# Own-token products of a hybrid transformer layer on four column quarters instead of two column halves

**Profiler page.** One profiled execution on the slowest core, in us unless ns is written; L12 is line 12 of the kernel. 1 busy time (PEld: TensorE's weight loads), 2 busy tenths in 40 slices (PEclk: granted clock), 3 DMA queues, 4 the chain that ended last, 5 costly groups with the idle time before them and its releaser, 6 DMA issues.

```text
span 354.1 us, 8810 instructions; the slowest of 8 cores (341.5 to 354.1 us)
## 1 busy us (share of the span) xinstructions
PE 326.9 (92%) x3926; PEld 248.9 (70%) x3926; DVE 140.8 (40%) x378; ACT 116.4 (33%) x250; POOL 3.9 (1%) x11
## 2 busy tenths in 40 slices
PE   0599999999999999999999997998999999999972
PEld 0488889767778776999866876877667566666630
DVE  0666729959746120012139533206202223222242
ACT  1635909021226050310262303323124332222251
POOL 0020000000010000000000000000000000000000
PEclk9998889999996998999989999989999999999997
DMA  6999999279995595750499399999669999999001
GB/s 68 310 340 324 328 337 301 118 249 305 324 344 213 153 339 225 250 226 2 134 355 345 130 305 334 333 346 389 231 233 314 316 331 344 350 341 392 34 2 30
DMA packets 16482, 91.55 MB, mean 259 GB/s; under 512 B 1981, under 2 KB 4925, under 8 KB 6461
## 3 DMA queue, kind: packets, MB, share of 16 engines
q1 hardware_dynamic: 16445, 90.99, 76.1%
HBM read 90.72 MB, written 0.26 MB: 257 GB/s over the span
## 4 chain that ended last, share of the span: by engine, by line
PE 84%; DMA 6%; DVE 5%; issue 2%; ACT 2%; SPq 0%; DVEq 0%
PE ps L705 26%; PE ps L715 13%; PE ps L632 9%; PE ps L634 8%; PE ps L633 8%; PE ps L1000 6%; DMA raw<-ws 4%; DMA xT<-xT 3%; PE ps L892 2%; PE ps L734 2%; PE ps L837 2%; PE ps L898 1%; DVE memL L1260 1%; PE ps L725 1%; PE ps L736 1%
## 5 line engine op out<-in xcount | busy, mean ns | idle before, releaser
L1260 DVE SCALAR_TENSOR_TENSOR cv<-ps,par,cv 128x64 f32<-128x64 f32 x88 | 18.9, 278 | 54.1 <-ACT cv L1034 53.7
L705 PE MATMUL ps<-raw,x2T 128*64 128x256 f32 x352 | 40.1, 380 | 0.0
L705 PE MATMUL ps<-raw,h_own 128*64 128x256 f32 x320 | 39.2, 401 | 0.0
L705 PEld LDWEIGHTS ps<-raw,x2T 128*64 128x64 f32 x352 | 25.0, 137 | 16.3 <-issue 5.0
L632 PE MATMUL ps<-hH,wH 128*128 128x512 f32 x48 | 21.5, 448 | 13.1 <-DVE hL L1260 13.1
L705 PEld LDWEIGHTS ps<-raw,h_own 128*64 128x64 f32 x320 | 23.2, 144 | 12.8 <-issue 3.0
L1034 ACT ACTIVATE cv<-ps,par 128x64 f32<-128x64 f32 x44 | 14.2, 403 | 41.6 <-PE ps L736 41.6
L1000 PE MATMUL ps<-raw,act 128*64 128x512 f32 x88 | 22.6, 637 | 2.2 <-DVE act L1253 2.2
L715 PE MATMUL ps<-raw,x2near 128*32 128x128 f32 x704 | 22.5, 282 | 0.0
L715 PEld LDWEIGHTS ps<-raw,x2near 128*32 128x32 f32 x704 | 19.4, 113 | 3.9 <-issue 3.9
L1050 ACT ACTIVATE wH<-raw 128x2048 fp32r<-128x2048 f32 x7 | 13.4, 1908 | 25.4 <-DMA raw<-ws 13.9
(11 more groups left out here) (303 smaller groups left out, 568.5 us busy)
## 6 DMA issues: line engine op xcount, KB each, us to landing
raw<-ws SPq DMA_DIRECT2D x76, 1024.0 KB, 11.7
xT<-xT SPq DMA_DIRECT2D x4, 512.0 KB, 10.3
xtok<-xw SPq DMA_DIRECT2D x1, 2048.0 KB, 19.7
vr<-ws SPq DMA_DIRECT2D x2, 1024.0 KB, 8.0
raw<-ws SPq DMA_DIRECT2D x4, 256.0 KB, 8.6
raw<-ws SPq DMA_DIRECT2D x2, 512.0 KB, 12.4
memT<-memT SPq DMA_DIRECT2D x1, 1024.0 KB, 6.8
decay<-decay SPq DMA_DIRECT2D x1, 528.0 KB, 14.6
```

Source lines behind the costliest of these rows:

```text
L705: pe.matmul(own, xo[:, kk, :], v[:, k, OB * s:OB * s + OB], start=kk == 0, stop=kk == n - 1, skip_group_check=True)
L1260: emit(dve.scalar_tensor_tensor(o, a, s, b, op0, op1), to)
```

**Timings so far.**

| what | value |
|---|---|
| time, median of 3 runs | 354.57 us (351.37 to 354.68) |
| time of the profiled execution | 355.85 us |
| its span on the slowest core (core 7) | 354.1 us |
| spans of the 8 cores | 341.5 to 354.1 us |
| mean granted TensorE clock, core 7 | 0.948 of full speed |
| TensorE busy | 326.9 us, 92% of the span |
| weight loads into TensorE busy (they overlap matmuls) | 248.9 us, 70% |
| VectorE, ScalarE busy | 140.8 us, 116.4 us |
| TensorE on the chain that ended last | 84% of the span |
| read from memory | 90.72 MB |

**Reference program.**

```python
h = rms_norm(x, norm_mix_g)
parts = jnp.split(h @ w_in, ...)          # 10 products of 512 columns are "slots" on the own tokens
...                                       # retention and gated recurrence: scores times values
yb = jnp.einsum('bsnc,ncd->bsnd', ys, w_branch)
x = x + jnp.sum(sigmoid(gates) * yb, axis=2) @ w_out
x = x + mem_xattn(rms_norm(x, norm_mem_g), ...)     # @ w_mq, attention, @ w_mo
z = rms_norm(x, norm_ffn_g) @ w_up                  # 1024 -> 2 * 2816
zc = conv_b + sum(shift(z, j) * conv_w[j] for j in range(3))
a, u = jnp.split(zc, 2, axis=-1)
x = x + (silu(a) * u) @ w_down                      # 2816 -> 1024
```

**Modification.** Each own-token matmul of 64 stationary columns is replaced by two of 32 columns with the same streamed weights: rows 0 to 31 and 32 to 63 of the own tokens go to neighbouring column quarters. The streamed columns of each matmul stay 256 (slots), 128 (values) and 512 (down). The near-token matmuls are left as they are. `OWN` is 64 and `QT` is 32.

```diff
@@ tiled: the slots
                         for s in range(2):
-                            own = ps[OWN * s:OWN * s + OWN, G[name].bank, 0:OB]
-                            pe.matmul(own, xo[:, kk, :], v[:, k, OB * s:OB * s + OB], start=kk == 0,
-                                      stop=kk == n - 1, skip_group_check=True)
+                            for t in range(2):
+                                o = OWN * s + QT * t
+                                pe.matmul(ps[o:o + QT, G[name].bank, 0:OB], xo[:, kk, QT * t:QT * t + QT],
+                                          v[:, k, OB * s:OB * s + OB], start=kk == 0, stop=kk == n - 1,
+                                          skip_group_check=True)
@@ the values
                     for h in (0, 2, 1, 3):
                         o = T * (RET_ORDER.index(h) if kind == "r" else h)
-                        own = ps[OWN * (h // 2):OWN * (h // 2) + OWN, G[name].bank, P * (h % 2):P * (h % 2) + P]
-                        pe.matmul(own, src[:, k, o + HALO:o + T], value(kind, k, h), start=k == 0 and h % 2 == 0,
-                                  stop=k == KD - 1, skip_group_check=True)
+                        for t in range(2):
+                            row, c = OWN * (h // 2) + QT * t, o + HALO + QT * t
+                            pe.matmul(ps[row:row + QT, G[name].bank, P * (h % 2):P * (h % 2) + P],
+                                      src[:, k, c:c + QT], value(kind, k, h), start=k == 0 and h % 2 == 0,
+                                      stop=k == KD - 1, skip_group_check=True)
@@ down
                     for s in range(2):
-                        last = pe.matmul(ps[OWN * s:OWN * s + OWN, G["dn"].bank, :], act2[i % 2][:, k, :],
-                                         v[:, k, :, s, :], start=i == 0 and k == 0, stop=i == CH - 1 and k == 1,
-                                         skip_group_check=True)
+                        for t in (0, QT):
+                            o = OWN * s + t
+                            last = pe.matmul(ps[o:o + QT, G["dn"].bank, :], act2[i % 2][:, k, t:t + QT],
+                                             v[:, k, :, s, :], start=i == 0 and k == 0, stop=i == CH - 1 and k == 1,
+                                             skip_group_check=True)
```

**Effect.** The edit cost 0.67% of the run time.

The changed kernel takes 356.52 us (median of 20 runs, 353.36 to 359.71) where the kernel before takes 354.22 us in the same comparisons (20 runs). The ratio is 1.0067 with a 95% interval of 1.0044 to 1.009: slower by 0.7%, where 349.0 us was forecast. Some executions run longer with a die at a lower clock, whatever the kernel; the ratios here are of the others, so a ratio need not be the quotient of two medians. The profiled execution took 356.44 us, its slowest core (core 1) a span of 354.0 us. The granted TensorE clock of the 8 cores is 0.974 to 0.989 of full speed, against 0.948 to 0.971 before.

The account below looks back on a forecast made before the run. The prediction took TensorE to bound the kernel where the change acts; streaming stays equal, and 40 removed width changes of 0.15 us save 6.0 us, nearly all on the path. It forecast 349.0 us, between 343 and 354.

Parts of the forecast that it names:

- The streaming does not shrink and the quarters work side by side: Own-token groups: twice the records on four quarters fill the array as long; 59 ns per quarter record, 112 ns per half.
- A change of width drains the array, about 0.15 us each, some 40 of them go: Between groups of different width: 33 changes to near groups and some 7 directly back vanish, 40 x 0.15 = 6.0 us.
- all 40 places: Width changes in first-norm slots, values, branches, output, memory and up products, plus some 7 near-to-own: 6.0 us forecast.
- The loads of 32 columns hide behind the matmuls: Own-token groups: 32-column weight loads keep up with the near group's faster pace, so they should hide here too.
- Nothing but TensorE is busy in all of a pass: Feed-forward loop: TensorE is busy in all of each pass and nothing else is, so it bounds the kernel.
- 1080 more matmul records cost nothing, or at most 2.8 ns each: Own-token products: extra records add no array time; in the opposing case 2.8 ns each, 3 us in all.
- The fear named for the other side: Near group's excess paid per record, 2.8 ns, adding 3 us: 357.6 us; no own chance, 0.08 for over 1% slower.
- Nearly all of it on the path: Whole kernel: nearly all of the 6.0 us from removed width changes would shorten the kernel's time.

Follow-up runs that it names:

- The kernel with halves and as many instructions: Kernel before, each own-token matmul kept on column halves but cut into two of half the streamed columns, 5038 matmul records: 362.99 us, ratio 1.0133.
- the three other kernels with more TensorE instructions: Kernel before with own matmuls cut in two, 362.99 us; changed kernel with one-eighth weight loads in the loop, 353.56 us; changed kernel with loop on halves, 355.32 us.
- the light kernel before: Kernel before, loading one eighth of each weight slot in the feed-forward loop: 354.98 us, ratio 0.9945.

**Why the prediction was wrong.**

The forecast was 349.0 us, faster by 1.5%; the kernel became slower by 0.7%. The main cause is the supply of instructions. The change takes TensorE from 3926 to 5038 matmul records, each with a weight load, and makes it stop for its next block of 256 instructions: 11.2 us in all on the slowest core, nothing before the change. (With one short wait of another kind the profile's "issue" waits sum to 11.8 us there and to 7.7 us in the mean of the eight cores.)

- **The streaming does not shrink and the quarters work side by side: right.** 64 records of 256 columns take 3.45 to 3.59 us, as 32 records on halves did.
- **A change of width drains the array, about 0.15 us each, some 40 of them go: right in size where it can be measured.** The near group of the loop fell from 1.89 to 1.75 us, and an own group directly behind a near group from 3.60 to 3.45 us. Ten passes of the loop take 73.6 us before the change and 72.1 us after it where nothing stops TensorE, 0.15 us for each pass. The 5.6 us for all 40 places (40 x 0.14) is an estimate; ahead of the loop the stops hide it. The Trainium skill, "TensorEngine Tiling (Array Packing)", section "Key Properties", says that changing the tiling mode drains TensorE; the trace agrees, with these 0.14 us.
- **The loads of 32 columns hide behind the matmuls: right.** The group times above hold twice the loads.
- **Nothing but TensorE is busy in all of a pass: misread.** The two passes of the kernel before that the forecast cites have the DMA engines 0.99 and 0.97 busy. With this traffic cut to an eighth in the loop, the changed kernel's stops there are gone.
- **1080 more matmul records cost nothing, or at most 2.8 ns each: this step failed.** The sum counted what an instruction costs in the array and left out what it costs to bring it. The trace counts 1112 more records, each with its load. Without a stop, a pass in the loop has some 300 records (152 matmuls, 148 loads in 7.55 us), so 256 instructions last 6.4 us; before, 110 matmuls and as many loads took 7.69 us, 8.9 us for 256. In the loop of the changed kernel a new packet starts 4.65 us (median) after the block before was begun, takes 0.9 us and can be used 1.4 us after it has landed: 7.0 us, more than the 6.4 us that a block lasts. In the kernel before the packet starts 2.1 us (median) after the block was begun, 4.4 us with the same two terms, far less than 8.9 us. So the change shortened the block and the packet came later as well; why it came later is open. On the slowest core the longest stop, 4.4 us, is in the dense stretch of the values, 192 records on quarters in 5.4 us, where it met weight loads (DMA engines 0.88 to 1.01 busy from 167 to 171 us); on four of the eight cores that stretch has no stop.
- **The fear named for the other side was a cost per record in the array, 357.6 us: close in time, wrong in kind.** The kernel with halves and as many instructions has the stops too (1.9 to 6.4 us a core), and the changed kernel without most of the weight traffic in the loop has none there. The 2.8 ns were taken from 1.71 us for a near group, which no run shows; the near group takes 1.75 us without a change of width.
- **Nearly all of it on the path: the stops are too.** They are on the chain that ended last. With one eighth of the weights loaded in the loop, so that packets start at once (lag about 0), ten passes of the changed kernel take 72.1 us where they took 76.4 to 80.2 us, and those of the kernel before with equally light loads 73.6 us: the forecast gain is there when the instructions come in time. With the loop alone put back on halves, its stops are gone and the ten passes take the 73.6 us of before.

The "issue" waits are not the whole loss. In those ten passes they sum to 1.8 to 4.4 us a core (median 3.3 us), while the changed kernel takes 4.3 to 8.1 us (median 6.6 us) more than it does with light loads. The rest goes in and next to passes with stops, while TensorE has work by its records; that parts of the array stand in turn behind a stop would fit, but is not shown.

That the loss ended at only 0.7% is luck as far as the forecast goes. In the two profiles (executions of 355.85 and 356.44 us) the loop takes 4.6 us more (median of the cores, 90.9 to 95.5 us), but it starts 4.3 us earlier (its first own-token product, 252.2 to 247.9 us), although the stretch ahead of it has stops of 1.7 to 8.3 us a core as well. There the first matmul comes 2.5 us earlier, and the lowered clock takes less (by the traces' clock records an estimated 4.7 us in the mean of the cores, 10.5 us before). Neither is a term of the forecast's sum, and neither has a known cause (below).

The Trainium skill, "Runtime: NRT & Kernel Launch", section "Instruction fetch mechanics", says that the sequencer fetches blocks of 16 KiB, 256 instructions, over a DMA queue of its own, and that the cost of a block's boundary is mostly hidden. The trace agrees on the blocks (packets of 16,384 bytes, stops 256 instructions apart); on the cost the measurement differs beside full weight traffic, up to 4.4 us at a boundary, and agrees in the loop with light loads, where no boundary has a stop.

**What to carry to other kernels.**

Count TensorE's instructions in time, matmuls and loads: here 256 of them in 8.9 us cost nothing, and 256 in 6.4 us met packets that came after about 7 us, beside weight loads that kept the DMA engines fully busy. The 7 us is a reading of this loop and no constant: it was about 4.4 us in the kernel before. A stop of TensorE in the middle of a group that the profile calls "issue", at multiples of 256 instructions, is the sign of it, and its length is a lower bound of the loss: in this loop about half of it. Smaller matmuls pay only where the instructions can be brought in time. A change of the stationary operand's width costs about 0.14 us, worth removing if the instruction count allows it.

**What was not expected of the hardware.**

- An instruction packet of 16 KB, 0.7% of the DMA engines' time in all, starts 4.65 us (median) after TensorE goes on to a new block in the changed kernel's loop, where weight loads fill the engines, 2.1 us in that of the kernel before, where they fill them too, and about 0 where they do not.
- The first matmul starts at 8.6 to 10.9 us after the change and at 11.2 to 13.4 us before; the three other kernels with more TensorE instructions start at 8.5 to 12.0 us, the light kernel before at 10.9 to 13.1 us. On the chains the first load, of `xT`, takes 6.56 us after and 9.81 us before. Why is open; it helped the changed kernel, as said above.
- The granted clock was higher after the change (0.974 to 0.989, against 0.948 to 0.971). With the loop's weights light the changed kernel was granted 0.941 to 0.968, in another comparison. Ahead of the loop that run has the same instructions and weights as the changed kernel, so these alone do not raise the clock; the cause stays open. The granted clock also fell behind a stop: after the 4.4 us in which TensorE stood, the granted clock is 0.50 (1.2 GHz) from 173 to 176 us.
